# Latent attention taken two heads at a time, its rotated products on half the rows each, and its latent projections as block pairs

### What is the reference?

```python
DEPTH_2 = 2; CTX_LEN = 256; SEQ = 256; MLA_HEADS = 8; MLA_NOPE = 128; MLA_ROPE = 64; MLA_V = 128
...
def _attend(qn, qr, kn, kr, v):
    s = (jnp.einsum('bhqd,bhkd->bhqk', qn, kn, preferred_element_type=jnp.float32)
         + jnp.einsum('bhqd,bkd->bhqk', qr, kr, preferred_element_type=jnp.float32)) * MLA_SCALE
    pr = jax.nn.softmax(s, axis=-1)
    return jnp.einsum('bhqk,bhkd->bhqd', pr.astype(v.dtype), v)
...
def _mla_queries(pt, p, cos, sin, rope):
    cq = _rms_norm(pt[6], p['mla_q_norm'])
    q = _heads(cq @ p['mla_wuq'], MLA_HEADS)
    qn, qr = q[..., :MLA_NOPE], q[..., MLA_NOPE:]
    if rope:
        qr = _apply_axial_rope(qr, cos, sin)
    return qn, qr

def _mla_keys(pt, p, cos, sin, rope):
    ckv = _rms_norm(pt[7], p['mla_kv_norm'])
    kv = _heads(ckv @ p['mla_wukv'], MLA_HEADS)
    kn, v = kv[..., :MLA_NOPE], kv[..., MLA_NOPE:]
    kr = pt[8]
    if rope:
        kr = _apply_axial_rope(kr, cos, sin)
    return kn, kr, v

def _mla_mixer(parts, cparts, p, cos, sin, last):
    kn_c, kr_c, v_c = _mla_keys(cparts, p, cos, sin, False)
    kn, kr, v = _mla_keys(parts, p, cos, sin, True)
    qn, qr = _mla_queries(parts, p, cos, sin, True)
    y = _merge_heads(_mla_latent(qn, qr, kn, kr, v, kn_c, kr_c, v_c)) @ p['mla_wo']
    if last:
        return y, None
    qn_c, qr_c = _mla_queries(cparts, p, cos, sin, False)
    return y, _merge_heads(_attend(qn_c, qr_c, kn_c, kr_c, v_c)) @ p['mla_wo']
...
def _token_mixer(h, hc, p, cos, sin, last):
    parts = _split_cols(h @ p['w_in'] + p['b_in'])
    cparts = _split_cols(hc @ p['w_in'] + p['b_in'])
    y_a, yc_a = _gla_mixer(parts, cparts, p, last)
    y_b, yc_b = _mla_mixer(parts, cparts, p, cos, sin, last)
    y = _merge_branches(parts, (y_a, y_b, _conv_module(parts[9], p)), p)
    if last:
        return y, None
    yc = _merge_branches(cparts, (yc_a, yc_b, _conv_module(cparts[9], p)), p)
    return y, yc
...
```

### Which lines change?

- The first two of three blocks of the query latent, in both layers, and both blocks of the key and value latent in layer 0 are computed as pairs. All pairs of this part use the turned input blocks that the gates' pairs already made; the set made for the convolution's pairs alone goes.
- Two heads run together: a step is one query tile of two heads. The rotated products take 64 rows each, the even head the upper and the odd head the lower half, against one unpadded key; the padded copies go. Their order is product, product, rotated, rotated.
- Transposes follow one step (two heads) behind. In layer 0 ScalarE copies those of odd query tiles. The gate products at the end stand between the last steps.
- One tile of the first block's gates (gate 7) is computed earlier, ahead of the last S5 output product, and a piece of the adaptive modulation takes its place.

The diff, cut to its core:

```diff
-PRS = 3
+PRS = 4
 GATES_AHEAD = 3
 ADA_OUT = 17
 ADA_OUT_2 = 2
-ADA_HEADS = (2, 5)
+ADA_PAIRS = (0, 2)
+TAPS_PAIR = ((3, 3, 3, 3), 6)
 BLOCKED = ('f1', 'l0', 'l1')
 DOWN = [(0, 4), (8, 4), (16, 3)]
 DOWN_BANKS = [("P1", "A", 0), ("P2", "A", 1), ("P6", "B", 0), ("P5", "B", 1), ("P3", "C", 0), ("P7", "D", 0), ("P4", "E", 0)]
 ADA_FFN1 = ()
+GLU_LAYERS = (0,)
...
-        kz = [alloc(512) for _ in range(2)]
         qn = [alloc(512) for _ in range(2)]
-        kn = [alloc(512) for _ in range(2)]
+        kn = [alloc(512) for _ in range(3)]
         qr = [alloc(512) for _ in range(2)]
         qrs = [alloc(TX) for _ in range(2)]
-        vh = [alloc(4, P) for _ in range(2)]
-        sb_pr = sb[:, top[0]:top[0] + 1024].rearrange("p (a b) -> p a b", b=512)
+        vh = [alloc(4, P) for _ in range(3)]
         pr = [alloc(512) for _ in range(PRS)]
         pT = [alloc(4, 512) for _ in range(2)]
         mO = alloc(MH, 512)
         sqm = alloc(3, 512)
+        qn += [sqm[:, 0, :], sqm[:, 1, :]]
+        kn += [sqm[:, 2, :]]
         rsm = alloc(512)
+        vh.append(rsm.rearrange("p (a b) -> p a b", b=P))
         smx = alloc(PRS, 4)
-        krs = alloc(TX)
+        krs = qrs[1]
...
-        glu_src = Source(("glu", 0), TX, lambda k: H[:, k, :], H, flat(mO).rearrange("p (t k c) -> p t k c", t=4, k=4))
-        glu_pairs = Pairs(TX, [flat(a)[:, 0:3 * 4 * P].rearrange("p (a b c) -> p a b c", a=3, b=4) for a in pT], flat(sb_pr).rearrange("p (a b) -> p a b", b=TX),
-                          [("up2", 0, m) for m in range(2, DT)])
+        after_turns = e_top + 7168 + 16 * TX
+        glu_pairs = [Pairs(w // 2, [area(a, 3, 4, P) for a in (e_top + 7168 - 4 * P - 3 * 4 * P, e_top - 896)], parts_at(after_turns, w // 2),
+                           [("cqp", l, 0)] + ([("ckvp", l, 0)] if l == 0 else []) + [("up2", l, m) for m in range(2, DT)])
+                     for l, w in enumerate((512, TX))]
...
-            a_gate1(7)
...
+                if i == len(g.seq) - 1:
+                    pair_sums(glu_pairs[l], 0)
...
-            for m in range(3):
-                project(("cq", l, m), "w_in_2", l, [IN0["cq"] + m * P], DT, hr(n), n)
-            for m in range(2):
-                project(("ckv", l, m), "w_in_2", l, [IN0["ckv"] + m * P], DT, hr(512), 512)
+            g, s = glu_pairs[l], gate_src[l]
+            t_pair(g, ("cqp", l, 0), s, "w_in_2", l, IN0["cq"], IN0["cq"] + P)
+            project(("cq", l, 2), "w_in_2", l, [IN0["cq"] + 2 * P], DT, hr(n), n)
+            if l == 0:
+                t_pair(g, ("ckvp", l, 0), s, "w_in_2", l, IN0["ckv"], IN0["ckv"] + P)
+            else:
+                for m in range(2):
+                    project(("ckv", l, m), "w_in_2", l, [IN0["ckv"] + m * P], DT, hr(512), 512)
...
+        def a_mla_pair(l, key, name, dst):
+
+            g = glu_pairs[l]
+            b = [pc(("b_in", l, name), m) for m in range(2)]
+            for i, bias in enumerate((b[0], None, b[0], b[1])):
+                a_pair_part(g, key, i, bias=bias)
+            act.wait_ge(tensor_jobs, at(("job", (key, "b"))))
+            act.activation(dst[:, 1, 0:g.hn], bank((key, "b"))[:, 0:g.hn], ACT.Identity, bias=b[1]).then_inc(scalar_steps, A.step(("free", (key, "b"))))
+
+        def v_mla_pair(l, key, dst):
+            hn = glu_pairs[l].hn
+            v_pair_parts(glu_pairs[l], key, lambda e, c: dst[:, e, c * hn:(c + 1) * hn])
...
-                v_turns(glu_src)
+                pair_sums(glu_pairs[l], 1)
+            v_mla_pair(l, ("cqp", l, 0), cq)
+            if l == 0:
+                v_mla_pair(l, ("ckvp", l, 0), ckv)
             ve.wait_ge(scalar_steps, at(("free", ("kr", l))))
-            for e in range(2):
-                ve.memset(kz[e][64 - 64 * e:128 - 64 * e, :], 0.0).then_inc(vector_steps, V.step())
-            rope(krT, krs, ("krs", l))
-            for e in range(2):
-                ve.tensor_copy(kz[e][64 * e:64 * e + 64, :], krT[64 * e:64 * e + 64, :]).then_inc(vector_steps, V.step(("kr", l)))
+            rope(krT, krs, ("krs", l), ("kr", l))
...
-        def t_mla_scores(l, n, hd, qt, k0):
-            e, p, r0 = hd % 2, (hd // 2) % 2, 64 * (hd % 2)
-            pe.wait_ge(scalar_steps, at(("free", ("kn", l, hd))))
-            pe.wait_ge(vector_steps, at(("qr", l, hd - hd % 2)))
+        def t_mla_scores(l, n, p, qt, k0):
+
+
+            pe.wait_ge(scalar_steps, at(("free", ("kn", l, 2 * p + 1))))
+            pe.wait_ge(vector_steps, at(("qr", l, 2 * p)))
             pe.wait_ge(vector_steps, at(("kr", l)))
-            o = open_job(("sc", l, hd, qt))
-            pe.matmul(o[:, k0:512], qn[e][:, qt * P:(qt + 1) * P], kn[e][:, k0:512], start=True, stop=False)
-            ins = pe.matmul(o[:, k0:512], qr[p][:, qt * P:(qt + 1) * P], kz[e][:, k0:512], start=False, stop=True)
-            ins.then_inc(tensor_jobs, close_job(("sc", l, hd, qt)))
+            o = [open_job(("sc", l, 2 * p + e, qt)) for e in range(2)]
+            toks = slice(qt * P, (qt + 1) * P)
+            for e in range(2):
+                hd = 2 * p + e
+                pe.matmul(o[e][:, k0:512], qn[hd % 4][:, toks], kn[hd % 4][:, k0:512], start=True, stop=False)
+            for e in range(2):
+                rows = slice(64 * e, 64 * e + 64)
+                ins = pe.matmul(o[e][:, k0:512], qr[p % 2][rows, toks], krT[rows, k0:512], start=False, stop=True)
+                ins.then_inc(tensor_jobs, T.step(("job", ("sc", l, 2 * p, qt))) if e == 0 else close_job(("sc", l, 2 * p + 1, qt)))
 
         def spare_of(n, hd, qt):
-            return (hd * (n // P) + qt) % PRS
+            return 2 * (((hd // 2) * (n // P) + qt) % 2) + hd % 2
 
         def prev_q(n, hd, qt):
-            i = hd * (n // P) + qt - PRS
-            return (i // (n // P), i % (n // P)) if i >= 0 else None
+            s = (hd // 2) * (n // P) + qt - 2
+            return (2 * (s // (n // P)) + hd % 2, s % (n // P)) if s >= 0 else None
...
+        def turned_by_act(l, qt):
+            return l == 0 and qt % 2 == 1
+
+        def a_mla_pt(l, n, hd, qt, k0):
+            if not turned_by_act(l, qt):
+                return
...
+                act.wait_ge(tensor_jobs, at(("job", ("mo", l, hd - 2))))
+            act.wait_ge(tensor_jobs, at(("job", ("pt", l, hd, qt))))
+            act.copy(pT[hd % 2][:, k0 // P:4, qt * P:(qt + 1) * P],
+                     bank(("pt", l, hd, qt))[:, k0:512].rearrange("p (a b) -> p a b", b=P)).then_inc(scalar_steps, A.step(("free", ("pt", l, hd, qt))))
...
-            pe.wait_ge(vector_steps, at(("free", ("pt", l, hd, n // P - 1))))
+            for qt in range(n // P - 2, n // P):
+                pe.wait_ge(*step_of(("free", ("pt", l, hd, qt))))
...
-        def next_parts(n, hd, qt):
-
-            if hd + 1 >= MH:
+        def steps_of(n):
+
+            return [(s // (n // P), s % (n // P), 0 if s % (n // P) < 2 else TX) for s in range(MH // 2 * (n // P))]
+
+        def next_parts(n, p, qt):
+
+            if p + 1 >= MH // 2:
                 return ()
+            a, b = 2 * p + 2, 2 * p + 3
             if n == 512:
-                return {0: ("qr", "qn"), 1: ("kn",), 2: ("qrs", "vh"), 3: ()}[qt]
-            return {0: ("qr", "qn"), 1: ("kn", "qrs", "vh")}[qt]
-
-        def gates_at(n):
-
-            return [(MH - 1, 1), (MH - 1, 2)] if n == 512 else [(MH - 1, 0), (MH, 0)]
+                return {0: (("qr", a), ("qn", a)), 1: (("qn", b), ("kn", a)), 2: (("qrs", a), ("kn", b), ("vh", a)), 3: (("vh", b),)}[qt]
+            return {0: (("qr", a), ("qn", a), ("qn", b), ("kn", a), ("kn", b), ("qrs", a)), 1: (("vh", a), ("vh", b))}[qt]
+
+        FIRST_PARTS = (("qr", 0), ("qn", 0), ("qn", 1), ("kn", 0), ("kn", 1), ("qrs", 0), ("vh", 0), ("vh", 1))
...
+            for w, hd in FIRST_PARTS:
+                parts[w](l, n, hd)
+            steps = steps_of(n)
+            for s, (p, qt, k0) in enumerate(steps):
+                t_mla_scores(l, n, p, qt, k0)
+                for w, hd in next_parts(n, p, qt):
+                    parts[w](l, n, hd)
+                if s == len(steps) - 1:
+                    t_gate(l, n, 1, 0)
+                if l == 0 and qt == 3 and p in ADA_PAIRS:
+                    more_ada()
+                if qt == 1 and p:
+                    for e in range(2):
+                        t_mla_pv(l, n, 2 * p - 2 + e)
+                if s:
+                    for e in range(2):
+                        t_mla_pt(l, n, 2 * steps[s - 1][0] + e, *steps[s - 1][1:])
+            t_gate(l, n, 1, 1)
+            for e in range(2):
+                t_mla_pt(l, n, MH - 2 + e, *steps[-1][1:])
             t_gate(l, n, 1, 2)
+            for e in range(2):
+                t_mla_pv(l, n, MH - 2 + e)
...
+            for s, (p, qt, k0) in enumerate(steps):
+                if n == TX and qt == 1 and p + 1 < MH // 2:
+                    v_mla_head_in(l, n, 2 * p + 2)
+                if s:
+                    for e in range(2):
```

(167 more changed lines are left out.)

16 lines of the change are left out of this document (10 added, 6 removed).

### What does the profiler show before the change?

One profiled execution on the slowest core, in us unless ns is written; L12 is line 12 of the kernel. 1 busy time (PEld: TensorE's weight loads), 2 busy tenths in 40 slices (PEclk: granted clock), 3 DMA queues, 4 the chain that ended last, 5 costly groups with the idle time before them and its releaser, 6 DMA issues. The chain is left out here.

```text
span 2774.5 us, 42272 instructions
## 1 busy us (share of the span) xinstructions
PE 2667.0 (96%) x16692; PEld 2135.4 (77%) x16692; DVE 1821.2 (66%) x3709; ACT 769.6 (28%) x1642; POOL 86.6 (3%) x115
## 2 busy tenths in 40 slices
PE   9978999999999999999999999999997999999997
PEld 8747799968676848664457688888696977788997
DVE  7862289634886317786846766645439638768997
ACT  2132234132643121331031432300335222223430
POOL 0000000000221000000000000000003000000000
PEclk9999999999999999999999999999998999999999
DMA  5371644432332222211222222222320332244443
GB/s 205 121 256 62 214 160 168 173 121 84 115 115 99 92 68 85 76 61 61 104 78 78 105 89 78 92 92 96 106 84 32 115 130 83 78 143 145 168 168 122
DMA packets 86739, 313.60 MB, mean 113 GB/s; under 512 B 9440, under 2 KB 11488, under 8 KB 86288
## 3 DMA queue, kind: packets, MB, share of 16 engines
q1 hardware_dynamic: 85040, 304.25, 30.9%
q0 software_dynamic: 1504, 6.64, 0.7%
HBM read 309.81 MB, written 1.05 MB: 112 GB/s over the span
## 5 line engine op out<-in xcount | busy, mean ns | idle before, releaser
L600 PE MATMUL ps<-sb 128*128 128x128 f32 (+1 forms) x7392 | 1152.8, 318 | 5.5 <-ACT sb L676 2.3
L600 PEld LDWEIGHTS ps<-sb 128*128 128x128 f32 x7392 | 1068.6, 191 | 92.7 <-issue 8.3
L903 PE MATMUL ps<-sb 128*128 128x256 f32 (+1 forms) x2864 | 842.9, 453 | 5.6 <-DVE sb L969 3.6
L903 PEld LDWEIGHTS ps<-sb 128*128 128x128 f32 x2864 | 543.8, 191 | 290.0 <-issue 225.9
L2854 DVE SCALAR_TENSOR_TENSOR sb<-sb 128x512 f32<-128x512 f32 (+1 forms) x480 | 275.4, 615 | 8.7
L613 DVE TENSOR_TENSOR sb<-sb 128x512 f32<-128x512 f32 x143 | 98.3, 687 | 121.3 <-PE ps L600 90.0
L772 ACT COPY sb<-ps 128x256 f32<-128x256 f32 (+1 forms) x162 | 54.8, 338 | 325.3 <-PE ps L600 258.0
L676 ACT COPY sb<-ps 128x128 f32<-128x128 f32 (+1 forms) x252 | 75.3, 299 | 219.2 <-PE ps L600 214.5
L3285 DVE SCALAR_TENSOR_TENSOR sb<-sb 128x512 f32<-128x512 f32 (+1 forms) x176 | 101.0, 615 | 15.7 <-ACT sb L3236 10.7
L615 DVE TENSOR_TENSOR sb<-sb 128x512 f32<-128x512 f32 x143 | 98.9, 692 | 4.9
L709 PEld LDWEIGHTS ps<-sb 128*128 128x128 f32 x896 | 100.4, 192 | 0.1
(11 more groups left out here) (433 smaller groups left out, 2680.8 us busy)
## 6 DMA issues: line engine op xcount, KB each, us to landing
sb<-in_w SPq DMA_DIRECT2D x574, 512.0 KB, 3.6
sb<-in_two POOLq DMA_DIRECT2D x2, 1088.0 KB, 8.2
sb<-in_x SPq DMA_DIRECT2D x2, 512.0 KB, 4.8
sb<-in_ctx POOLq DMA_DIRECT2D x1, 1024.0 KB, 9.0
sb<-in_v_bias POOLq DMA_DIRECT2D x2, 512.0 KB, 5.0
out_xt<-sb SPq DMA_DIRECT2D x1, 1024.0 KB, 4.8
sb<-in_par SPq DMA_DIRECT2D x1, 764.0 KB, 6.6
sb<-in_s5b POOLq DMA_DIRECT2D x1, 512.0 KB, 7.8
```

The lines of the kernel that those rows point to most:

```text
L600: ins = pe.matmul(o, w, xs(i), start=(fresh and i == 0), stop=(i == len(ws) - 1), skip_group_check=True)
L903: ins = pe.matmul(o[:, i * n:(i + 1) * n], w, rhs(k), start=(k == 0), stop=(k == kt - 1))
```

### How fast was the old version?

| what | value |
|---|---|
| median of three runs | 2786.36 us (2777.64 to 2787.31) |
| the profiled execution: time, span | 2776.32 us, 2774.5 us |
| busy over the span: PE, VectorE, ScalarE | 96%, 66%, 28% |
| mean granted clock of TensorE | 0.985 |
| 1140 to 1160 us (layer 0): PE, VectorE, ScalarE busy | 20.00, 19.30, 5.28 us |
| 1160 to 1180 us (layer 0) | 20.00, 15.86, 5.41 us |
| 1180 to 1200 us (layer 0) | 19.30, 18.68, 6.36 us |
| 1200 to 1220 us (layer 0) | 20.00, 16.13, 5.41 us |
| 1220 to 1240 us (layer 0) | 19.34, 18.72, 5.50 us |
| 1240 to 1260 us (layer 0, the end) | 17.44, 11.96, 9.00 us |
| 2300 to 2340 us (layer 1) | 40.00, 34.77, 12.39 us |
| 2340 to 2380 us (layer 1) | 40.00, 32.50, 10.06 us |
| 2380 to 2420 us (layer 1, the end and what follows) | 38.56, 25.39, 11.38 us |

### Faster or slower?

New time over old: 0.9956, so close to no change.

The changed kernel takes 0.9956 of the time of the kernel before, 95% interval 0.994 to 0.9972, over 20 executions each: 0.44% faster, about 12 us of 2779. The medians stand closer together, 2775.52 us (2759.92 to 2781.69) against 2779.12 us (2771.97 to 2794.71). The changed kernel is at 2763.9 us (9 executions) and 2777.8 us (11). The kernel before, in 31 executions timed beside the experiments, is at 2777.8 us (11) and 2791.7 us (20), so the gain is 13.8 to 14.0 us. Its 20 executions in the comparison above, whose clocks are not on record, split by their times alone into 2777.8 us (12) and 2790.8 us (8), a gain of 13.0 to 13.9.

What follows compares the result with a forecast made beforehand. The prediction took both latent attentions to be bound by TensorE. Rotated products 12, latent pairs 2 and waits 4 us summed to 18 us saved, so 2768 us, between 2754 and 2783.

Steps and rivals of the forecast that it cites:

- the less likely of the two cases: Whole kernel: time within 0.5% of the kernel before, chance 0.33, against 0.61 for faster by over 0.5%.
- TensorE bounds both attentions, as long as VectorE is not waited for: Both latent attentions: TensorE busy nearly throughout, VectorE with some room, so TensorE time taken out should shorten the program.
- The rotated products save 12 us, two thirds of the ideal: Attention scores: 64-row products side by side save at best 17.5 of 35 us; two thirds taken, 12 us.
- a second weight load: Rotated products on separate halves: the rest of the ideal gain, beyond about two thirds, goes to this load.
- The latent pairs save 2 us: Latent projections: each pair takes 6.1 us instead of 7.0; two in layer 0, a smaller one in layer 1: 2 us.
- Half of the waits go, 4 us: Layer 0's transposes waited 4.2 us, layer 1's end had nearly 5 us VectorE work; gate products between save half.
- the chain: End of layer 1: nearly 5 us of VectorE work stood on the chain that ended last.
- The moved gate tile gives nothing: Gate tile moved by the change: no gain counted in the sum.
- The rival, a step in lockstep costing 1 us in each of 16 steps with no overlap: Layer 0's attention: scores, maxima, transposes wait for VectorE each step, halves not overlapping: 2796 us; slower had chance 0.06.

### Why was the prediction right in direction and partly wrong in its sum?

Forecast was 2768 us, 18 us saved, with 61% for more than 0.5%. Measured was 2775.5 us, in the range of 2754 to 2783, and a gain of 0.44%, about 12 us, or 13 to 14 between executions of equal mean granted clock: faster, but within 0.5%, the less likely of the two cases. Its base, 2786 us, was the median of three executions, two of which had times of the slower group; over 20 the kernel before has 2779.1 us.

The main cause is the two rotated products running side by side on their halves of the array. With both on the same half, all else equal, the kernel took 2775.9 us instead of 2763.9 at the same clock, 12 us more, which is nearly the time of the kernel before (2777.8); at the lower clock it was 16 us more. Four instructions of 512 columns take 1.06 us side by side, 1.91 one after the other. In the Trainium skill, "TensorE: Matmul & The Clock Gate", section "Part 3: Packing small matmuls — row/col tiling", products at different rows of the array run concurrently; the trace agrees, with 1.91/1.06 = 1.8.

Point by point, where a step is one query tile of two heads:

- *TensorE bounds both attentions, as long as VectorE is not waited for.* The first half held. The condition failed in the last steps. With the convolution's taps of those steps left out (three steps in layer 0, one in layer 1) the kernel was 8.5 to 9.4 us faster. Of that, 6.5 us are TensorE's waits for the normalisation, 7.6 us with these taps ahead of it in VectorE's queue and 1.1 without them.
- *The rotated products save 12 us, two thirds of the ideal.* Mis-sized: about 8 us are left, and the missing part is not where the prediction put it, in a second weight load. The halves overlap in full: side by side the rotated products of a step take 1.06 us (512 columns) and 0.63 (256), and one alone between full products, in the kernel with a full product put between the halves, takes 1.05 and 0.63. What the sum left out is the passing between products on 128 and on 64 rows, twice a step. In that other kernel, with two passings more, a step took 4.12 us instead of the 3.73 that the same number of products took with both on one half: 0.2 us a passing. It falls on both sides of the change: a step of both heads went from 3.44 to 2.87 us and from 1.73 to 1.59, and the products behind it take 0.1 us longer. That leaves 16 x 0.47 + 8 x 0.04, 8 us of an ideal 17; with 256 columns the passings eat nearly all. In the Trainium skill, "TensorEngine Tiling (Array Packing)", section "Key Properties", a change of the tiling mode drains the engine; the 0.2 us fits that, though no run here shows a drain itself. What the trace shows is that the first weight load at a passing starts only with its product (1134.23 and 1135.29 us), 0.76 us after the load before it ended, while in a stream of such products the gaps between loads are 0.24 us.
- *The latent pairs save 2 us.* Mis-sized by more than half: undone, they cost 4.9 to 6.1 us. The 16 products of a pair's two blocks are 32 instructions in the trace, and the sum priced 16 at the cost of one instruction. A pair takes 12.18 us instead of 13.77.
- *Half of the waits go, 4 us.* This step failed, with its sign. In and around the two attentions TensorE waited for 8.0 and 1.4 us before and for 6.6 and 3.6 us after. The 1.8 us ahead of the first convolution pair went, but the tails stayed: 3.9 us in layer 0 and 2.6 us in layer 1 where the transposes wait for the normalisation. The gate products stand behind these waits or are shorter than VectorE's taps. Nor was there as much to win in layer 1 as was read from the chain: while its nearly 5 us of VectorE work ran, TensorE had products to do and waited 0.6 us.
- *The moved gate tile gives nothing.* Put back, the kernel was 2.7 to 2.8 us slower at the same clock, on few executions: a small gain at most, within the spread of a group (6 us) and not shown clearly. The trace has the tile fill 5.1 us of a wait of 6.8 and leave 2.3 us more open where it stood.
- *The rival, a step in lockstep costing 1 us in each of 16 steps with no overlap,* did not come: before layer 0's last pair of heads TensorE waited only 0.9 us in its steps.

With these sizes the sum is 8 + 5 - 1 = 12 us, and up to 3 more from the tile, against 13 to 14 measured. That 18 came as near is in part luck: the pairs gave more than forecast, the waits and the rotated products less.

The parts undone one by one cost 12 to 16, 5 to 6 and 3 us, 20 to 25 together, and the whole gained 13 to 14. Most of the difference is the passings, which stay in all these kernels, about 24 x 0.4 = 9 us. No run took the two heads together alone, so this remainder is worked out, not shown.

### What carries over to other kernels?

Two products with at most 64 rows each go next to each other, on different halves (here also into different banks, which no run varied), with as few changes between full and half rows as the order allows: at 0.2 us a change, two halves of 256 columns, f32, gain almost nothing here. A pad of zeros to 128 rows costs what a full product costs, 0.86 us for 512 columns. When TensorE gets faster, look at what stands in VectorE's queue ahead of the work that TensorE waits for at the end of the stage, where no projections are left to fill in. Count instructions, not products of the source, when a row's time is divided by its count.

### What did the runs show of the hardware?

- Half-row products are not cheaper by themselves: four instructions of 64 rows and 512 columns on one half take 1.91 us, four of 128 rows 1.72; the 0.19 more is what a rotated product between full ones loses at its two changes (1.05 us instead of 0.86).
- The same program takes 13 to 18 us more in some executions, and the granted clock says where. In the changed kernel's profile:

```profile
200.00:250.00 50.00, 43.05 (x1426) 41.17 (x1427) 17.63 (x30) 14.21 (x28) 0.00 (x0) 0.94 0.18 64
250.00:280.00 30.00, 29.14 (x224) 25.13 (x226) 7.29 (x16) 1.50 (x4) 0.00 (x0) 0.50 0.00 1
```

In that of the kernel before:

```profile
200.00:250.00 50.00, 43.47 (x1456) 40.80 (x1458) 18.16 (x31) 14.23 (x28) 0.00 (x0) 0.97 0.20 74
250.00:280.00 30.00, 25.57 (x250) 18.82 (x247) 8.63 (x19) 2.23 (x5) 0.00 (x0) 1.00 0.41 152
```

The clock stood at 0.50, the lower of its two levels (1.2 GHz), for the chunk products between 250 and 280 us; by 859 us the kernel before had a lead of 15.75 us (859.20 against 874.95 for the same product). What the engine did ahead of it is nearly the same in both: a long run of 64x64 products, then gaps of about 1 us or less. The five other profiles, all with a mean clock of about 0.98, have 0.50 to 0.56 there too, also the one with the gate tile put back. By the mean clock, of 44 executions of the kernel before 25 had the low clock, of 60 of the changed kernel and its variants with the tile moved 32. What decides it in one execution stays open.
